# Setup and first block of an eight-core hybrid decoder: S5 output tables moved from GpSimd to VectorE, and the sample-state decay put into its update

## The edit

GpSimd no longer makes the output tables. VectorE makes them after its operations of the first projection, and ScalarE the masked copies (`CAT`, `DG`) in block 0. The load of `w_s_glu` and `w_o` is issued after those tables, and was issued after the last cast of `w_in`. The first norms and half of the `B4` copies stand between the casts, the last cast is VectorE's, and the `KT` products and masks are in block 0. GpSimd's decay of `S0` is part of VectorE's update, now one operation for each state and pair of heads; the masks `kendm` are made by ScalarE. Buffers are laid out anew to suit. Cut to its core, engine by engine:

GpSimd:

```diff
-        T.after(g, "pool_tables")
-        g.wait_ge(*T.at("params"))
-        g.wait_ge(*T.at("PW"))
-
...
-        nq(g.tensor_tensor(CAre, xb(Cre), pwb(PWre), ALU.mult))
-        nq(g.tensor_tensor(tPA, xb(Cim), pwb(PWim), ALU.mult))
-        nq(g.tensor_tensor(CAimN, xb(Cre), pwb(PWim), ALU.mult))
-        seq(g.tensor_tensor(tPB, xb(Cim), pwb(PWre), ALU.mult))
-        nq(g.tensor_tensor(CAre, CAre, tPA, ALU.subtract))
-        seq(g.tensor_tensor(CAimN, CAimN, tPB, ALU.add))
-        seq(g.tensor_scalar(CAimN, CAimN, -1.0, None, ALU.mult), ("CA",))
-        g.wait_ge(*T.at("wcast", 7))
+        g.wait_ge(*T.at("setup_pe"))
+        g.wait_ge(*T.at("tables_act"))
...
         def MIDG(b):
-            if b.first:
-                yield 20
-                g.wait_ge(*T.at("S0b", 7))
-                g.wait_ge(*T.at("ebl", 0))
-                for pr in range(2):
-                    g.tensor_tensor(S0[:, :, pr, :], S0[:, :, pr, :],
-                                    ebls[0][:, pr, 0:NSEQ].unsqueeze(2).to_broadcast([128, NSEQ, 128]),
-                                    ALU.mult).then_inc(*T.up("pool_mix", ("S0e",)))
```

The queue of SyncE (loads):

```diff
-            if i == 2:
+            if i == 1:
                 for k in range(2):
...
         def STATES():
             yield 3
-            s.wait_ge(*T.at("setup_dve"))
-            s.wait_ge(*T.at("setup_act"))
-            s.wait_ge(*T.at("setup_pe"))
+            s.wait_ge(*T.at("wcast", 6))
             s.wait_ge(*T.at("wcast", 7))
             s.dma_start(out=h0t.rearrange("p a b c -> p (a b c)"), in_=h0d).then_inc(*T.up("dma_h0", ("h0t",), by=16))
```

TensorE (`START` is merged with the front of block 0, `START2` with its middle):

```diff
 
         mm = p.matmul
         p.wait_ge(*T.at("identb"))
-        p.wait_ge(*T.at("mask2"))
-        for ri in range(2):
+
+        def b4(ri):
             p.wait_ge(*T.at("Xm", ri))
...
-        p.wait_ge(*T.at("bbm"))
-        p.wait_ge(*T.at("CA"))
-        for ft in range(4):
...
-            full(ins, "KT", ft, also=(("setup_pe",),))
-        p.wait_ge(*T.at("wcast", 7))
-        p.wait_ge(*T.at("wcast", 6))
+        b4(0)
+
+        def START():
+            yield 26
+            b4(1)
+
+        def START2():
+            yield 14.5
+            p.wait_ge(*T.at("bbm"))
+            p.wait_ge(*T.at("CA"))
+            for ft in range(4):
+                bk = take("v", "KT", ft)
...
+                full(ins, "KT", ft, also=(("setup_pe",),))
...
+            if b.first:
+                p.wait_ge(*T.at("wcast", 7))
+                p.wait_ge(*T.at("wcast", 6))
```

ScalarE:

```diff
-        casts(0, 8)
-        for ri in range(2):
+        def nstat(k, ntok):
...
+        def b4(ri):
             for q in range(4):
                 a.wait_ge(*T.at("full", "B4", ri, q))
                 a.copy(B4[:, 4 * q:4 * q + 4, ri, :], bank("a", "B4", ri, q).rearrange("p (j x) -> p j x", j=4)).then_inc(
-                    *T.up("act_tables", ("free", "B4", ri, q), ("B4",), ("setup_act",)))
+                    *T.up("act_tables", ("free", "B4", ri, q), ("B4",)))
...
+        casts(0, 3)
+        nstat(0, 128)
+        nstat(1, NMETA)
+        casts(3, 5)
+        nmul(0, 128)
+        nmul(1, NMETA)
+        casts(5, 6)
+        b4(0)
+        casts(6, 7)
+
+        def START():
+            yield 27
+            b4(1)
+
+        def START2():
+            yield 2
+            a.wait_ge(*T.at("CA"))
+            a.wait_ge(*T.at("dlo"))
+            for g2 in range(2):
+                for reim, CA in ((0, CAre), (1, CAimN)):
+                    a.mul(CAT[:, :, :, reim, g2 * 16:g2 * 16 + 16], CA[:, 1:T5 + 1, :, :].rearrange("p s r j -> p r s j"),
+                          mask2[:, g2:g2 + 1]).then_inc(*T.up("act_tables"))
+            for ft in range(4):
+                a.mul(DG[:, ft, 0, :], identb, dhf[:, ft:ft + 1]).then_inc(*T.up("act_tables"))
+                a.mul(DG[:, ft, 1, :], identb, dlo[:, ft:ft + 1]).then_inc(*T.up("act_tables", ("tables_act",)))
...
+            if b.first:
+                a.wait_ge(*T.at("col1"))
+
+                def kmask(q):
+                    if q >= 2:
+                        a.wait_ge(*T.at("full", "Us", 2 * q - 3))
+                    T.after(a, "act_mid")
+                    for i in range(4):
+                        a.mul(kendm[q % 2][:, i, :], kendT[:, 0, :, :].rearrange("p r x -> p (r x)"),
+                              col1[:, 4 * q + i:4 * q + i + 1]).then_inc(*T.up("act_mid", ("kendm", q)))
+                yield 7
+                kmask(0)
+                kmask(1)
...
+            if b.first:
+                for q in (2, 3):
+                    yield 24.5 + 0.8 * (q - 2)
+                    kmask(q)
+            yield 25 if not b.first else 26
+            if b.first:
+                a.wait_ge(*T.at("CA"))
             osq_(b)
```

VectorE:

```diff
-        nq(cp(Sp[:, :, 1], ANG[:, 0, 4, :]))
...
-        sq(cp(RT, MAG[:, 4, :].unsqueeze(2).to_broadcast([128, 16, 65])))
-        sq(v.memset(RT[:, :, 0:1], 0.0))
-        n5 = T5 + 1
+            if k == 16:
+                dst, _, ncols, sc = wload(7)
+                v.wait_ge(*T.at("gcol"))
+                v.wait_ge(*T.at("wst", 7))
+                ts(dst, wst[7 % NWS][:, 0:ncols], sc, None, ALU.mult).then_inc(*T.up("dve_wcast", ("wcast", 7)))
...
-        v.wait_ge(*T.at("CA"))
-        for g2 in range(2):
-            for reim, CA in ((0, CAre), (1, CAimN)):
-                nq(ts(CAT[:, :, :, reim, g2 * 16:g2 * 16 + 16], CA[:, 1:n5, :, :].rearrange("p s r j -> p r s j"),
-                      mask2[:, g2:g2 + 1], None, ALU.mult))
-        v.wait_ge(*T.at("rowm"))
-        for ft in range(4):
-            v.wait_ge(*T.at("full", "KT", ft))
-            kv = bank("v", "KT", ft)[:, 0:16 * T5].rearrange("p (t j) -> p t j", t=T5)
-            nq(tt(KT[:, ft, :, :].rearrange("p t (m j) -> p t m j", m=8), kv.unsqueeze(2).to_broadcast([128, T5, 8, 16]),
-                  rowm.unsqueeze(1).unsqueeze(3).to_broadcast([128, T5, 8, 16]), ALU.mult), ("free", "KT", ft),
-               ("tables_dve",))
...
-            nq(ts(DG[:, ft, 0, :], identb, dhi[:, ft:ft + 1], None, ALU.mult))
-            sq(ts(DG[:, ft, 1, :], identb, dlo[:, ft:ft + 1], None, ALU.mult), ("tables_dve",), ("setup_dve",))
-        v.wait_ge(*T.at("wcast", 7))
-        v.wait_ge(*T.at("setup_act"))
-        v.wait_ge(*T.at("setup_pe"))
-        for src, dst in ((CT, CTs), (ST, STs)):
-            nq(cp(dst[:, :, 0:SCOL].rearrange("p r (q l) -> p r q l", l=3),
-                  src[:, :, 0:3].unsqueeze(2).to_broadcast([128, 16, NSEQ, 3])))
-            nq(cp(dst[:, :, SCOL:XCOL], src[:, :, 0:5]))
-        nq(cp(RTs[:, :, 0:SCOL].rearrange("p r (q l) -> p r q l", l=3),
-              RT[:, :, 0:3].unsqueeze(2).to_broadcast([128, 16, NSEQ, 3])))
...
+        def START():
+            yield 37
+            v.wait_ge(*T.at("wcast", 5))
+            v.wait_ge(*T.at("full", "B4", 1, 3))
+            for src, dst in ((CT, CTs), (ST, STs)):
+                nq(cp(dst[:, :, 0:SCOL].rearrange("p r (q l) -> p r q l", l=3),
+                      src[:, :, 0:3].unsqueeze(2).to_broadcast([128, 16, NSEQ, 3])))
+                nq(cp(dst[:, :, SCOL:XCOL], src[:, :, 0:5]))
+            nq(cp(RTs[:, :, 0:SCOL].rearrange("p r (q l) -> p r q l", l=3),
+                  RT[:, :, 0:3].unsqueeze(2).to_broadcast([128, 16, NSEQ, 3])))
+            sq(cp(RTs[:, :, SCOL:XCOL], RT[:, :, 0:5]))
+            yield 38
+            n5 = T5 + 1
+            nq(cp(CAre[:, 0, :, :], Cre))
+            nq(ts(CAimN[:, 0, :, :], Cim, -1.0, None, ALU.mult))
+            nq(tt(CAre[:, 1:n5], xb(Cre, n5), pwb(PWre, n5), ALU.mult))
+            nq(tt(tPA, xb(Cim, n5), pwb(PWim, n5), ALU.mult))
+            nq(stt(CAimN[:, 1:n5], xb(Cre, n5), -1.0, pwb(PWim, n5), ALU.mult, ALU.mult))
+            sq(tt(tPB, xb(Cim, n5), pwb(PWre, n5), ALU.mult))
+            nq(tt(CAre[:, 1:n5], CAre[:, 1:n5], tPA, ALU.subtract))
+            nq(tt(CAimN[:, 1:n5], CAimN[:, 1:n5], tPB, ALU.subtract), ("CA",))
+            v.wait_ge(*T.at("gcol"))
+            sq(cp(dhi, dsk))
+            nq(cp(dhf, dhi))
+            sq(tt(dlo, dsk, dhi, ALU.subtract), ("dlo",))
+
+        def START2():
+            yield 15
+            v.wait_ge(*T.at("rowm"))
+            for ft in range(4):
+                v.wait_ge(*T.at("full", "KT", ft))
+                kv = bank("v", "KT", ft)[:, 0:16 * T5].rearrange("p (t j) -> p t j", t=T5)
+                nq(tt(KT[:, ft, :, :].rearrange("p t (m j) -> p t m j", m=8), kv.unsqueeze(2).to_broadcast([128, T5, 8, 16]),
+                      rowm.unsqueeze(1).unsqueeze(3).to_broadcast([128, T5, 8, 16]), ALU.mult), ("free", "KT", ft),
+                   ("tables_dve",))
...
-                v.wait_ge(*T.at("kendT", 0))
-                v.wait_ge(*T.at("col1"))
-
-                def kmask(q):
-                    tt(kendm[q % 2], kendT[:, 0, :, :].rearrange("p r x -> p (r x)").unsqueeze(1).to_broadcast([128, 4, 256]),
-                       col1[:, 4 * q:4 * q + 4].unsqueeze(2).to_broadcast([128, 4, 256]), ALU.mult).then_inc(
```

(122 more changed lines are left out.)

47 lines of the change are left out of this document (15 added, 32 removed).

## The computation

```python
h = rms_norm(x, g_pre_mix)
q, k, v, g, gk_lr, u = jnp.split(h @ w_in, cuts, axis=-1)
...
# gated linear attention (GLA), chunk by chunk
S = exp(b_last)[..., None] * S + einsum('bhsd,bhsv->bhdv', k_end, v)
...
# S5: complex diagonal state, zero-order hold
abar = exp(lam * dt); bb = (abar - 1) / lam * b
h_t = abar * h_{t-1} + bb u_t;  y5 = Re(c h_t) + d_skip * u
...
x = x + rms_norm(concat([o_gla, y5]) @ w_o, g_post_mix)
x = x + rms_norm((silu(hn @ w_gate) * (hn @ w_up)) @ w_down, g_post_ffn)
```

## Where the time went without the edit

| what | value |
|---|---|
| median of 3 runs | 1043.59 us (1042.94 to 1044.5) |
| span of the profiled execution (slowest core) | 1045.5 us |
| busy: TensorE, VectorE, ScalarE, GpSimd | 868.5, 542.2, 477.9, 106.9 us |
| GpSimd makes the output tables (7 operations, L365 to L371) | 14.85 to 34.08 us |
| VectorE: operations L1341 to L1349, all but one of 2 to 3 us | 14.90 to 33.91 us |
| VectorE ends `Xm` (L1368) | 46.52 us |
| share of the DMA engines in use, 40 to 50 and 50 to 60 us (w_s_glu and w_o among it) | 1.06, 1.04 |
| VectorE masks `kendm`, first two (L1507) | 2.36 us |
| VectorE masks `KT`, two and two (L1402) | 1.28, 1.29 us |
| VectorE: one 128x1024 product of tables (L1358) | 1.23 us |
| GpSimd multiplies the sample states (L413) | 99.77 to 108.94 us |

### One profiled run, no edit

One profiled execution on the slowest core, in us unless ns is written; L12 is line 12 of the kernel. 1 busy time (PEld: TensorE's weight loads), 2 busy tenths in 40 slices (PEclk: granted clock), 3 DMA queues, 4 the chain that ended last, 5 costly groups with the idle time before them and its releaser, 6 DMA issues.

```text
span 1045.5 us, 18643 instructions; the slowest of 8 cores (1025.6 to 1045.5 us)
## 1 busy us (share of the span) xinstructions
PE 868.5 (83%) x6752; PEld 488.5 (47%) x6752; DVE 542.2 (52%) x865; ACT 477.9 (46%) x828; POOL 106.9 (10%) x158
## 2 busy tenths in 40 slices
PE   0156477898987979885789899999999999999986
PEld 0145365665655555552434344444444444444474
DVE  6976878988877878887223312331133212321131
ACT  4546357767575756645433721542135321411131
POOL 7502211111111101100004000000000000000000
PEclk9998599999988989896889999999999999999999
DMA  8864363653726363467724923300231003100220
GB/s 263 173 163 97 122 126 73 133 139 60 171 56 144 80 132 69 101 170 247 237 106 99 213 37 121 121 1 1 75 107 61 1 1 121 61 1 1 81 81 22
DMA packets 43196, 106.40 MB, mean 102 GB/s; under 512 B 5057, under 2 KB 18514, under 8 KB 41954
## 3 DMA queue, kind: packets, MB, share of 16 engines
q1 hardware_dynamic: 28994, 85.28, 25.2%
q0 software_dynamic: 14112, 19.93, 14.2%
HBM read 102.42 MB, written 34.23 MB: 131 GB/s over the span
## 4 chain that ended last, share of the span: by engine, by line
PE 62%; DVE 17%; ACT 9%; issue 7%; DMA 4%; DVEq 0%; ACTq 0%; SPq 0%
PE bankA L901 13%; PE bankV L901 13%; PE pairW L954 8%; PE pairO L954 7%; PE bankA L646 5%; DMA x1r<-x_scratch 3%; PE pairO L888 2%; PE bankA L659 2%; PE bankV L646 2%; DVE tp L1556 2%; DVE X L1569 1%; DVE X L1560 1%; PE pairW L868 1%; PE pairW L888 1%; PE pairW L858 1%
## 5 line engine op out<-in xcount | busy, mean ns | idle before, releaser
L1650 DVE TENSOR_TENSOR actT<-sgt,bankV 128x512 bf16<-128x512 f32 (+1 forms) x110 | 66.2, 607 | 219.8 <-PE bankV L901 177.7
L1231 ACT ACTIVATE sgt<-bankA 128x512 f32<-128x512 f32 (+1 forms) x110 | 57.6, 533 | 168.3 <-PE bankA L901 155.3
L901 PE MATMUL bankA<-h2T,wgA 128*128 128x512 bf16 (+1 forms) x440 | 92.2, 354 | 6.9 <-ACT sgt L1231 6.9
L901 PE MATMUL bankA<-h2T,wgB 128*128 128x512 bf16 (+1 forms) x440 | 90.6, 349 | 3.6 <-ACT sgt L1231 3.6
L901 PE MATMUL bankV<-h2T,wuA 128*128 128x512 bf16 (+1 forms) x440 | 91.8, 353 | 0.8 <-DVE actT L1650 0.8
L901 PE MATMUL bankV<-h2T,wuB 128*128 128x512 bf16 (+1 forms) x440 | 90.8, 350 | 0.0
L646 PE MATMUL bankA<-hT,win 128*128 128x256 bf16 (+3 forms) x648 | 81.3, 286 | 9.1 <-ACT vb L1043 6.8
L646 PEld LDWEIGHTS bankA<-hT,win 128*128 128x128 bf16 (+1 forms) x648 | 64.0, 105 | 21.3 <-issue 11.2
L901 PEld LDWEIGHTS bankA<-h2T,wgA 128*128 128x128 bf16 x440 | 40.4, 100 | 49.0 <-issue 9.7
L901 PEld LDWEIGHTS bankV<-h2T,wuA 128*128 128x128 bf16 x440 | 40.8, 100 | 43.6 <-issue 2.9
L901 PEld LDWEIGHTS bankV<-h2T,wuB 128*128 128x128 bf16 x440 | 40.1, 99 | 42.5 <-issue 1.8
(11 more groups left out here) (295 smaller groups left out, 1544.6 us busy)
## 6 DMA issues: line engine op xcount, KB each, us to landing
x_scratch<-xf SPq DMA_DIRECT2D x17, 512.0 KB, 3.7
x1r<-x_scratch SPq DMA_DIRECT2D x17, 512.0 KB, 5.5
x1o<-x_scratch SPq DMA_DIRECT2D x17, 512.0 KB, 4.4
wst<-w_in SPq DMA_DIRECT2D x8, 1032.0 KB, 8.9
xt<-xp SPq DMA_DIRECT2D x16, 512.0 KB, 6.2
xf<-xp SPq DMA_DIRECT2D x16, 512.0 KB, 11.3
yp<-ot SPq DMA_DIRECT2D x16, 512.0 KB, 2.9
wg_bf<-w_gate POOLq DMA_DIRECT2D x32, 176.0 KB, 4.4
```

The lines of the kernel that those rows point to most:

```text
L901: ins = mm(bk[:, 0:ng], lhsT=wt[half][:, kt, c0:c0 + 128], rhs=h2T[:, kt, 0:ng], start=kt == 0, stop=kt == 7)
L1231: actv(sgt[ff % 2][:, 0:ng], bank("a", "gate", gi, ff)[:, 0:ng], AF.Silu).then_inc(*T.up("act_ffn", ("free", "gate", gi, ff), ("sgt", gi, ...
L1650: tt(actT[:, ff, 0:ng], sgt[ff % 2][:, 0:ng], bank("v", "up", gi, ff)[:, 0:ng], ALU.mult).then_inc(*T.up("dve_ffn", ("free", "up", gi, ff) ...
```

## Measured

Run time went down by 1.3%.

The changed kernel takes 1029.93 us (median of 4 runs, 1024.5 to 1032.87) where the kernel before took 1043.28 (4 runs): ratio 0.9866, 95% interval 0.9833 to 0.9898, that is 10.6 to 17.4 us less, or 1.3%. The forecast was 1014 us, 29.6 less.

What follows compares the result with a forecast made beforehand. VectorE was taken to set the order in the first 70 us, and the weight casts to bind after the change. From 1043.6 us, 28 for the setup and 2 for block 0 were subtracted: 1014 us, range 1005 to 1026.

Steps and rivals of the forecast that it cites:

- the collision between GpSimd and VectorE: Setup: while GpSimd builds output tables (14.85 to 34.08 us), a 128x256 VectorE operation takes 3.07 us, 0.41 us afterwards.
- Setup: Start of kernel: transition tables end near 28 us instead of 46.5, first projection near 40 us, 27 to 28 us earlier.
- The weight casts: Setup, once the tables end earlier: the casts bind; their last had ended at 37.56 us, with ScalarE's first norms between them.
- Moved tables: Behind the first projection: sample and output tables, about 11 us together on VectorE, go where it idled 9.95 us.
- Block 0: GpSimd's multiply goes: one scan saves 3 us, the operation behind about as much; 4.6 us of masks leave VectorE.
- 2 us net: Block 0's credited gain, against KT masks (2.6 us), smaller updates (about 3 us more) and ScalarE's tables (some 6.5 us).
- Later blocks: Blocks after block 0: they should pass on the shift won earlier; no further gain was put in the sum.
- The strongest way to end slower: ScalarE's queue holds block 1's front, late 20 us w_o load stalls block 0's output: 1047 us; chance of slower 0.04.
- The rival: After the earlier start: TensorE's lower granted clock takes the gain back; posed with the experiments, no chance given.

## Afterwards

### Why the prediction was wrong

**The main cause of the gain is the end of the collision between GpSimd and VectorE in the setup.** That was forecast, and it holds: with GpSimd's seven table operations put back into the changed kernel the first projection came 11.3 us later (starts are compared here, as means of the 8 cores), block 1's scores, the first product of queries and keys in its attention, 11.2 of the 15.3 us that they had gained, and the kernel took 1039.28 us, 0.9937 of the time before [0.9905, 0.997] instead of 0.9866: over half of the gain was gone (7.4 us by the ratios, 9.4 by the medians). VectorE operations on 128x16 or 128x256 values, 0.17 and 0.42 us alone, then lasted about as long as the GpSimd operation beside them (2.35 against 2.38 us, 3.25 against 3.45). The Trainium skill, page "SBUF — State Buffer", section "Who interferes with whom", states that VectorE and GpSimd share a port pair and that a VectorE instruction with two inputs in SBUF contends with a GpSimd instruction that reads SBUF. By that rule these operations collide, and the trace agrees with the 2.35 us beside 2.38.

**Setup, forecast: transition tables at 28 us instead of 46.5, first projection near 40, 27 to 28 us earlier. Right in size.** The tables ended at 28.84 us and the projection started at 41.0 (mean of the cores), 26.8 us earlier. The stated terms alone (14.9 us, 3 for the freed operations, 12.6 from there to the end of the tables as before) make 30.5 us and not 28; that the six products behind them got narrower, 5.5 us in place of 7.1, was not named. The weight casts bound the start, as forecast, by way of their three buffers: VectorE's last cast waited 6.02 us for its block of w_in, and that block was asked for only at 30.59 us, when ScalarE's fifth cast had freed a buffer; the fourth cast had started 3.7 us after its own block had landed, behind the norms. With GpSimd's operations put back the tables ended 16.4 us later, of which 11.3 showed at the first projection. The other 15.5 us of its shift stayed in that kernel; they belong to the new order (sample and output tables behind the projection, norms and half of the `B4` copies between the casts), whose parts no run took apart.

**Moved tables, forecast: into VectorE's idle gap of 9.95 us behind the first projection. Nearly right.** The gap shrank to 0.62 us. But the power doublings and masks now ahead of the gate scan ended 0.24 us before it started, 2.8 us after its input was there (47.06 to 49.82 us). Together with the rest of block 0's front that cost 3.2 us: block 0's scores gained 23.6 of the 26.8.

**Block 0, forecast: GpSimd's multiply goes, masks and updates shift, ScalarE gets 6.5 us of tables ahead of block 1's transposes, "2 us net" in favour. This step failed.** Its VectorE part was right in kind: with only the fused decay put into the kernel before, the two scans went from 7.11 to 3.95 us, and the kernel took 0.996 of its time [0.9942, 0.9977]. But block 1's scores gained 15.3 us where the first projection had gained 26.8: 11.5 us lost instead of 2 won, which is most of the distance to the 1014 us forecast. 3.2 of them are the front of block 0 told above; 8.3 went between the scores of blocks 0 and 1, to ScalarE's in-order queue. The term that was mis-sized is ScalarE's: the named VectorE terms add up to some 5 us in favour, so a net of 2 leaves at most about 3 for ScalarE's tables, and nothing for the masks, which were counted where they left VectorE and not where they went. What this work held was a bank. TensorE's transposes of block 1 need the bank that ScalarE empties, and that copy stood behind the tables (TensorE idle 4.90 us), the last one behind eight state-key masks (3.40 us). With the tables moved behind the transposes block 1's scores came 5.0 us earlier and the kernel took 1025.05 us; with the masks moved as well, 7.8 us earlier, so that the shift of block 0's scores (22.6 us in that kernel) reached block 1's (23.1). The time then was 1025.06 us, the same as with the tables alone moved. Between the two blocks half a microsecond is won even so, and not the 3.4 us by which the fused decay alone had moved block 1's scores in the kernel before; where the rest went stays open.

**Later blocks, forecast: they pass the shift on. Right as far as block 1's scores are the start:** 15.3 us there, 15.5 at block 2's scores, 13.4 in the medians of the time.

**The strongest way to end slower** was forecast as ScalarE's queue together with a stall of block 0's output on the late w_o load (0.04 for slower). Its first half is what happened, at a size of 8 us and not of the whole shift; I had the mechanism in hand and gave it too little in the sum. Its second half did not come at the place named: w_o had landed at 108.24 us, and its first product came at 154.3. The load did something else: it filled the DMA engines (share 1.00 from 85 to 105 us, 0.98 from 105 to 125) while block 1's `U`, the S5 input that changes its layout by way of memory, went out and back. After the change that round trip was still just in time; with ScalarE's queue cleared (where the moved tables held the loads back, 6 us behind the `KT` products) it became a wait of 5.35 us, and of the 7.8 us won at block 1's scores 5.9 were left at block 2's (1025.06 us, 4.9 less than after the change). With the loads held back until `U` was there the wait was gone, and GpSimd's own work stood behind their issues instead (1030.77 us).

**The rival, that TensorE's clock takes the shift back, falls as an account of the 8 us.** In the changed kernel's slowest core the granted clock stood at 0.50 (the lower of the two levels, 1.2 GHz) from 70 to 100 us; TensorE had been busy for 1.1 of 5 us before, and for 2.1 to 2.4 of every 5 up to 80 us. With extra products in the waits it was 0.95 to 1.00 between 70 and 80 us on the slowest core, and block 1's scores started at the same 120.5 us, with a time of 1028.68 us: the projection came 2.1 us later, the way from it to the scores was 2.2 shorter. Behind that no run held the clock up, but the way from the projection to the scores shows no loss: 43.6 us in the changed kernel, 43.7 with the tables and masks moved and 45.7 in the kernel before, at mean granted clocks of 0.71, 0.75 and 0.72. The loss arose ahead of the projection, which came 15.4 us behind block 0's scores and not 5.1 as before. What a full clock from 85 to 110 us would give was not measured.

Open: the medians differ by 13.4 us, the shift at the feed-forward part in the two profiles is 17.6. Four runs of the changed kernel scatter by 8 us, so a few us between the landmarks and the end can't be placed. Whether some order of weight loads, masks and tables keeps all of the shift was not tried further.

### What to carry to other kernels

Before moving work to an engine that seems to have time, look at what stands behind it in that engine's queue: here a copy that empties a bank for TensorE, 5 us late, cost 5 us, although ScalarE was busy for under half of the span. Take work off GpSimd where VectorE's operations beside it last as long as GpSimd's own: here an operation of 0.17 us lost about as much as one of 0.42, so the GpSimd operations are what to count (seven of them, 19 us). And follow a shift through landmarks in every block: the loss shows between the two landmarks where the difference shrinks, long before the end.

### What the runs showed of the hardware

- A VectorE operation of 0.16 to 0.18 us (128x16) lasted 2.35 us beside one of GpSimd, with a start only 0.06 us after it. Another that started 0.01 us ahead of a GpSimd operation kept its 0.17 us.
- Beside loads that filled the DMA engines (share about 1) a small round trip through memory took four times as long: issue of `U`'s store to issue of its reload took 3.2 us before and 13.7 after; in the kernel with ScalarE's queue cleared the two transfers stand in the chain with 13.15 and 9.43 us.
- 18 issues of loads on GpSimd's queue held up its next arithmetic: VectorE waited 9.31 us for it in the kernel that issued them late.
